# Expert stream of a decoder step: where finished rows are spread, how slot 0 is refilled, and the order of the bias rows

**Trace summary.** The page is one execution under the profiler, slowest core; times in us unless marked ns, Lnnn a source line. Parts: engine busy times, 40 slices in busy tenths (PEclk is TensorE's granted clock), DMA queues, the critical chain, the costliest instruction groups (busy, mean ns, idle before and its releaser), DMA issues.

```text
span 1211.6 us, 15000 instructions
## 1 busy us (share of the span) xinstructions
PE 1147.9 (95%) x5862; PEld 509.1 (42%) x5863; DVE 373.6 (31%) x888; ACT 221.9 (18%) x445; POOL 54.3 (4%) x70
## 2 busy tenths in 40 slices
PE   7999889999999999999999999999999899999997
PEld 5876558864333333333333333333323233333332
DVE  2167871434222313222222222132212121222222
ACT  1237541442111110101010111111110101010102
POOL 2038100000000000000000000000000000000000
PEclk9999999998999999999999999999999999999999
DMA  9336338797999999999999999999999999999994
GB/s 371 102 110 246 141 124 311 278 376 290 397 431 425 428 427 428 428 427 427 428 428 427 428 427 427 428 426 429 427 427 427 428 427 428 427 426 429 427 429 204
DMA packets 44245, 451.92 MB, mean 373 GB/s; under 512 B 5516, under 2 KB 6440, under 8 KB 18055
## 3 DMA queue, kind: packets, MB, share of 16 engines
q1 hardware_dynamic: 41695, 436.94, 86.2%
q0 software_dynamic: 2480, 14.02, 3.0%
HBM read 448.56 MB, written 2.61 MB: 372 GB/s over the span
## 4 chain that ended last, share of the span: by engine, by line
PE 62%; DMA 21%; DVE 12%; ACT 2%; issue 2%; POOL 1%; SPq 0%; DVEq 0%; another core or an unknown queue 0%; ACTq 0%; POOLq 0%
PE psum L1238 21%; DMA mem<-in_w_up_dram 21%; PE psum L1275 16%; PE psum L719 5%; PE psum L1225 3%; PE psum L1013 2%; DVE mem L2202 2%; PE psum L1189 2%; DVE mem L2194 2%; DVE mem L2197 1%; PE psum L1216 1%; ACT mem L1686 1%; DVE mem L1950 1%; DVE mem L2199 1%; PE psum L1203 1%
## 5 line engine op out<-in xcount | busy, mean ns | idle before, releaser
L1238 PE MATMUL psum<-mem 128*64 128x512 f32 x2048 | 457.6, 596 | 14.0 <-DMA mem<-in_w_up_dram 13.4
L1238 PEld LDWEIGHTS psum<-mem 128*64 128x64 f32 x2048 | 142.8, 137 | 304.1 <-issue 274.8
L1275 PE MATMUL psum<-mem 128*64 128x512 f32 x1024 | 236.9, 600 | 0.0
L1275 PEld LDWEIGHTS psum<-mem 128*64 128x64 f32 x1024 | 66.6, 136 | 133.2 <-issue 112.6
L2194 DVE TENSOR_SCALAR mem<-psum 128x512 f32<-128x512 f32 x32 | 22.1, 691 | 275.3 <-PE psum L1238 275.3
L1686 ACT ACTIVATE mem<-mem 128x512 f32<-128x512 f32 x32 | 20.1, 629 | 467.6 <-DVE mem L2194 467.6
L2189 DVE TENSOR_TENSOR mem<-mem,psum 128x528 f32<-128x528 f32 x64 | 45.1, 704 | 130.4 <-PE psum L1225 130.4
L1412 ACT ACTIVATE mem<-psum 128x512 f32<-128x512 f32 (+5 forms) x129 | 62.9, 550 | 105.8 <-PE psum L719 46.1
L1225 PE MATMUL psum<-mem 128*128 128x264 f32 x256 | 65.5, 398 | 0.0
L2179 DVE TENSOR_SCALAR mem<-mem 128x64 f32<-128x64 f32 x99 | 24.9, 309 | 127.0 <-PE psum L1210 99.4
L1181 PE MATMUL psum<-mem 128*64 128x512 f32 x256 | 61.9, 605 | 1.0 <-DVE mem L2110 1.0
(11 more groups left out here) (343 smaller groups left out, 851.6 us busy)
## 6 DMA issues: line engine op xcount, KB each, us to landing
mem<-in_w_up_dram SPq DMA_DIRECT2D x128, 2048.0 KB, 32.7
mem<-in_w_down_dram SPq DMA_DIRECT2D x64, 2048.0 KB, 34.0
mem<-in_w_in_dram SPq DMA_DIRECT2D x8, 868.0 KB, 15.1
mem<-in_cache_mem_k_dram SPq DMA_DIRECT2D x1, 4096.0 KB, 19.9
mem<-in_cache_mem_v_dram SPq DMA_DIRECT2D x1, 4096.0 KB, 14.7
mem<-in_w_o_dram SPq DMA_DIRECT2D x1, 3072.0 KB, 12.1
mem<-in_w_mk_dram SPq DMA_DIRECT2D x2, 1024.0 KB, 7.1
mem<-in_w_mv_dram SPq DMA_DIRECT2D x1, 2048.0 KB, 10.5
```

Source lines behind the costliest of these rows:

```text
L1238: ins = pe.matmul(ps[64 * o:64 * o + 64, :], lhs, w[:, k % 2, g * 1024 + o * 512:g * 1024 + (o + 1) * 512], start=False, stop=(k == 7), sk ...
L1275: ins = pe.matmul(pso[64 * o:64 * o + 64, :], lhs, w[:, k % 4, o * 512:(o + 1) * 512], start=(k == 0), stop=(k == 7), skip_group_check=True)
```

**Starting point.**

- median of three runs: 1212.4 us (1211.68 to 1212.5)
- the profiled execution's own time: 1213.48 us
- its span: 1211.6 us
- TensorE (PE) busy: 1147.9 us, 95%
- VectorE (DVE) busy: 373.6 us, 31%
- ScalarE (ACT) busy: 221.9 us, 18%
- granted TensorE clock, mean: 0.993
- rate of all transfers, slices from 330 us on: 425 to 431 GB/s
- transfers of w_up: 128 of 2048 KB
- transfers of w_down: 64 of 2048 KB

**Task.**

```python
    def expert(acc, xs):
        wu, bu, wd, bd, c = xs
        h = tok @ wu + bu
        gate = jnp.minimum(h[:, :D_FF], SWIGLU_LIMIT)
        up = jnp.clip(h[:, D_FF:], -SWIGLU_LIMIT, SWIGLU_LIMIT)
        act = gate * jax.nn.sigmoid(SWIGLU_ALPHA * gate) * (up + 1.0)
        out = act @ wd + bd
        return acc + c[:, None] * out.astype(jnp.float32), None
```

**Modification.**

- In the loop body, the eight spreading products of an even expert move from its up product to its down product: four after the first half of the down product, four after the second. The even expert behind the loop keeps them in the up product. VectorE's additions and the copies to `outb` are put in the matching order.
- The refill of slot 0 by the body's first use, and by the first use behind the loop, goes as two transfers of 1024 KB; the first is issued when half of the part has been read (`row_read`).
- The very last part also goes as two transfers, with a semaphore of its own for the second.
- The bias rows and the gathering of sample rows stand before the turning of the activations, the turning of the tokens directly behind it; ScalarE copies in that order.
- The spread of row tile 2 (8 rows) into the final sums moves from before the last down product to behind it.

```diff
             load(w_mo_sb, w_mo[0].rearrange("h e n -> e h n"), "w_mo_in")
             wait_filled(sp, "wo", 7)
             load(vm, cache_mem_v[0].rearrange("b (t p) h e -> p b t (h e)", p=P), "vm_in")
+            def load_half(use, e, half, name):
+                o = use % PARTS - 4
+                src = w_down[0, bass.ds(e, 1), o * 512:(o + 1) * 512, :].rearrange("o (p c) n -> p (o c) n", c=4)
+                dst = weights(use).rearrange("p (c n) -> p c n", c=4)
+                sp.dma_start(dst[:, 2 * half:2 * half + 2, :], src[:, 2 * half:2 * half + 2, :]).then_inc(S(name), 16)
+
             def load_part(use, e):
                 part = use % PARTS
                 dst, name = weights(use), f"slot{use % RING}_in"
...
                     n, later = use // PARTS, use + RING
                     if use == 0 or later % PARTS == 0:
                         e = sp.value_load(item_e[0:1, bass.ds(j * BODY + later // PARTS, 1)], min_val=0, max_val=NE - 1)
+                    if use == 0:
+                        sp.wait_ge(S("row_read"), j + 1)
+                        load_half(later, e, 0, "slot0_in")
+                        part_read(j * BODY, 0)
+                        load_half(later, e, 1, "slot0_in")
+                        continue
                     part_read(j * BODY + n, use % PARTS)
                     load_part(later, e)
             e = sp.value_load(item_e[0:1, bass.ds(loops * BODY + 1, 1)], min_val=0, max_val=NE - 1)
-            for use in range(2):
-                part_read(loops * BODY, use)
-                load_part(use + RING, e)
+            sp.wait_ge(S("row_read"), loops + 1)
+            load_half(RING, e, 0, "slot0_in")
+            part_read(loops * BODY, 0)
+            load_half(RING, e, 1, "slot0_in")
+            part_read(loops * BODY, 1)
+            load_half(RING + 1, e, 0, "slot1_in")
+            load_half(RING + 1, e, 1, "last_half_in")
             part_read(loops * BODY, 2)
             load(gain_fin, norm_final.rearrange("(o d) -> o d", o=1).to_broadcast([P, D]), "gain_fin_in")
 
...
 
             def part_here(j, use):
 
-                pe.wait_ge(S(f"slot{use % RING}_in"), j * (16 * BODY * PARTS // RING) + 16 * (use // RING + 1))
+                first = use % RING == 0
+                extra = 16 if first and use >= RING else 0
+                pe.wait_ge(S(f"slot{use % RING}_in"), j * (16 * BODY * PARTS // RING + (16 if first else 0))
+                           + 16 * (use // RING + 1) + extra)
 
             def up_rows(w, g, k):
 
...
                                     start=False, stop=(k == 7), skip_group_check=True)
                 return ins
 
-            def up_product(j, i, n, pair):
+            def finished_rows(n, pair, half):
+
+                if half == 0:
+                    pe.wait_ge(S("rows_out"), n + 1)
+                    pe.wait_ge(S("rows_out2"), n + 1)
+                else:
+                    pe.wait_ge(S("y_added"), pair * 4 + 2)
+                spread_rows(half)
+
+            def up_product(j, i, n, pair, spreads):
 
                 pe.wait_ge(S("xet_copied"), n + 1)
                 for part in range(3):
...
                     for k in (2 * part, 2 * part + 1):
                         for g in range(2):
                             ins = up_rows(w, g, k)
+                        if i == 0 and k == 0:
+                            ins.then_inc(S("row_read"), 1)
                         if k % 2:
                             ins.then_inc(S("part_read"), 1)
-                        if i % 2 == 0 and k == 1:
-                            pe.wait_ge(S("rows_out"), n + 1)
-                            pe.wait_ge(S("rows_out2"), n + 1)
-                            pe.wait_ge(S("st_copied"), pair + 1)
-                            spread_rows(0)
-                        elif i % 2 == 0 and k == 3:
-                            pe.wait_ge(S("y_added"), pair * 4 + 2)
-                            spread_rows(1)
+                            if spreads and part < 2:
+                                finished_rows(n, pair, part)
                 use = i * PARTS + 3
                 part_here(j, use)
                 w = weights(use).rearrange("p (c n) -> p c n", c=2)
...
                 if ks[-1] % 4 == 3:
                     ins.then_inc(S(("part_read", "down_full")[half]), 1)
 
-            def expert(j, i, n, pair):
-
-                up_product(j, i, n, pair)
-                if i % 2 == 0:
+            def expert(j, i, n, pair, early=False):
+
+                up_product(j, i, n, pair, early)
+                if i % 2 == 1 or early:
                     pe.wait_ge(S("y_added"), pair * 4 + 4)
                 gather_prompts(n + 2)
+                pe.wait_ge(S("gate_ready"), n + 1)
+                pe.wait_ge(S("up_clipped"), n + 1)
+                bias_rows()
+                gather_samples()
                 pe.wait_ge(S("act_ready"), n + 1)
                 pe.wait_ge(S("st_copied"), pair + 1)
                 turn_activations()
-                bias_rows()
-                gather_samples()
+                turn_tokens(n + 2)
                 pe.wait_ge(S("actt_copied"), n + 1)
-                down_part(j, i, 0, (0, 1))
-                turn_tokens(n + 2)
-                down_part(j, i, 0, (2, 3))
+                down_part(j, i, 0, (0, 1, 2, 3))
                 if i % 2 == 1:
                     pe.wait_ge(S("gated_ready"), n + 1)
                     turn_slots(gated)
+                elif not early:
+                    pe.wait_ge(S("xet_copied"), n + 2)
+                    finished_rows(n, pair, 0)
                 down_part(j, i, 1, (4, 5, 6, 7))
+                if i % 2 == 0 and not early:
+                    finished_rows(n, pair, 1)
 
             tiles = [(psum[:, 0:1024], 0), (psum[:, 6 * 512:8 * 512], 1), (psum[:, 3 * 512:5 * 512], 2)]
 
...
                     if part == 0:
                         pe.wait_ge(S("gated_ready"), n + 1)
                         turn_slots(gated)
+                        pe.wait_ge(S("y_added"), pair * 4 + 4)
                         turn_residual(0)
                     elif part == 1:
                         turn_residual(1)
...
                 pe.wait_ge(S("act_ready"), n + 1)
                 turn_activations()
                 turn_residual(2)
-                spread_before_last(2)
                 pe.wait_ge(S("actt_copied"), n + 1)
                 down_part(j, 1, 0, (0, 1, 2, 3))
-                down_part(j, 1, 1, (4, 5, 6, 7))
+                down_part(j, 1, 1, (4, 5))
+                pe.wait_ge(S("last_half_in"), 16)
+                down_part(j, 1, 1, (6, 7))
 
             pe.wait_ge(S("expert_bias_in"), 32)
             pe.wait_ge(S("first_esel"), 1)
...
             with pe.Fori(0, loops) as j:
                 for i in range(BODY):
                     expert(j, i, j * BODY + i, j * (BODY // 2) + i // 2)
-            expert(loops, 0, loops * BODY, loops * (BODY // 2))
+            expert(loops, 0, loops * BODY, loops * (BODY // 2), early=True)
             last_expert(loops, loops * BODY + 1, loops * (BODY // 2))
             pe.wait_ge(S("rows_out"), loops * BODY + 3)
             pe.wait_ge(S("st_copied"), loops * (BODY // 2) + 3)
             for ps, r in tiles:
                 w = ROWS[r]
+                if r == 2:
+                    spread_before_last(2)
                 for o in range(2):
                     ins = pe.matmul(ps[0:w, o * 512:(o + 1) * 512], ST_l[64 * o:64 * o + 64, r * P:r * P + w],
                                     outb_l[64 * o:64 * o + 64, :], start=False, stop=True, skip_group_check=True)
...
                     turn_out(ST_l, pair + 1)
                 act.wait_ge(S("gate_ready"), n + 1)
                 act.activation(sig_b, gate_b, ACT.Sigmoid, scale=1.702).then_inc(S("sig_ready"), 1)
+                if not last:
+                    copy_tokens(n + 2)
                 act.wait_ge(S("actt_full"), n + 1)
                 act.activation(actT.rearrange("p c q -> p (c q)"), banks[2], ACT.Copy).then_inc(S("actt_copied"), 1)
                 if not last:
-                    copy_tokens(n + 2)
                     copy_turned(n + 2)
                 if b == 1 and not last:
                     turn_out(ST, pair)
                 if own_rows:
                     act.wait_ge(S("down_full"), n + 1)
+                    if b == 0:
+                        act.wait_ge(S("y_full"), pair * 4 + 4)
                     act.activation(outb[64 * b:64 * b + 64, 512:1024], banks[5][64:128, :], ACT.Copy
                                    ).then_inc(S("rows_out2"), 1)
 
...
             def expert(b, n, pair):
 
                 e = dve.value_load(item_e[0:1, bass.ds(n + 2, 1)], min_val=0, max_val=NE - 1)
-                if b == 0:
-                    for m in range(4):
-                        add_rows(pair, m)
                 activate(n)
                 if b == 1:
                     dve.wait_ge(S("st_full"), pair + 1)
...
```

(7 more changed lines are left out.)

**Predicted.** The prediction took transfers to bound the expert stream, so its dry start counts; 3.7 (stream start) + 0.4 (bias rows) + 0.9 (row tile 2) = 5.0 us saved, giving 1207.5 us, range 1205.3 to 1211.0.

**Outcome.** New time over old: 0.9974, so close to no change.

The changed kernel takes 1209.66 us, the median of ten runs (1207.77 to 1210.64), for 1212.45 us before (ten runs, 1211.1 to 1214.32). The ratio is 0.9974 with a 95% interval of 0.9966 to 0.9982, so it is 2.8 us faster.

A forecast was written before the change was run, and what follows sets the result against it.

The forecast's parts named there:

- What bounds the kernel: Expert stream after 300 us: transfers are the limit, at 425 to 431 GB/s, 4.9 us per part of 2048 KB.
- The stream gains 3.7 us from its start: Start of the expert stream: earlier releases after the dry spell gain about 3.7 us, kept since it never runs dry later.
- the seventh refill: Early in the stream: its end, followed from the releases at 4.9 us per part, moves from 330.2 to 326.5 us.
- The bias rows count 0.4 us at the end: Ahead of the turning: they fill TensorE's 0.5 us wait for VectorE, about 0.3 us per expert; 0.4 us counts.
- Row tile 2's spread gives 0.9 us: End of kernel: its 1.03 us move behind the last down product, beside work of ScalarE and VectorE, giving 0.9 us.
- The last part in two transfers gives almost nothing: End of the stream: the last part lands before TensorE asks for it, so splitting it gives almost nothing.
- The way it could have ended slower: Down product: spreads' new waits cost TensorE 4 us per expert pair, 15 pairs at 1.5 us, about 1230 us; slower 0.05.

**Why the prediction was partly right.**

The main cause of the measured 2.8 us (1212.45 to 1209.66 us) is that the spreads of finished rows no longer stand between the reading of one weight part and the next in the first expert. With that move alone the kernel took 1210.4 us, 2.5 us less than before; with everything changed but that move it took 1212.5 us, half a microsecond less than before. The loop's early releases come sooner, the transfers no longer run short at 300 and at 314 to 318 us, and from there on they run at 427 GB/s to the end, so what they are ahead early they stay ahead. With the move alone the ninth refill landed 2.9 us earlier than before and the last part of `w_up`, 840 us later, 2.6 us earlier: the same move in the later experts added nothing.

- **What bounds the kernel.** The prediction said that the transfers set the time of the stream. Right: the rate from 330 to 1180 us is 427 GB/s in both kernels, TensorE's wait for VectorE and ScalarE at the turning fell from 16.9 to 1.8 us, and its wait for weights rose from 13.4 to 23.3 us.
- **The stream gains 3.7 us from its start.** This is the term that was mis-sized. The transfers from 3 to 62 us after the loop's first product moved at 397 GB/s for 378, which is 2.6 us at 427. Of that, 1.5 us showed in the seventh refill, by which the prediction had counted (43.8 for 45.3), 2.8 in the ninth (53.6 for 56.4), and 2.0 at the last expert's gate product, for which the sum with the bias rows had 4.1. Three things were wrong in it. First, the half part was taken as read 2.7 us into the loop, half of 5.28; the first products ran at the lower clock (granted 0.66 of full speed from 285 to 290 us), and the half was issued at 3.8 us. Second, two transfers of 1024 KB were counted as 2.45 us each, one behind the other without a gap. They landed 3.7 us apart, and the part behind them 6.7 us later, for 4.9 in the full stream; the rate from 292 to 300 us was about 350 GB/s. Third, what is ahead in bytes was taken to be ahead in landings all along, while the landings were ahead by anything from 1.2 to 2.9 us.
- **How the 3.7 us split.** By the prediction's own steps, which had the seventh refill end at 326.5 us, a whole part released at 292.8 us and seven parts of 4.9 us behind each other would end at 327.1. So the half refill was worth 0.6 us and the moved spreads 3.1. The spreads alone gave 2.5. The halves gave nothing at the end: with the refill whole and the rest changed the kernel took 1209.4 us, no more than with halves; with the halves as the only change it took 1212.7 us for 1213.0, since the later dry spells swallow the earlier start.
- **The bias rows count 0.4 us at the end.** Not settled. The new order does take away the wait for VectorE, but in the loop it turns into waiting for weights, and at the end no run isolates it. With the new order and the halves but the spreads put back, the fifth refill was issued 0.6 us sooner (27.7 us into the loop for 28.3) and the rate from 3 to 62 us was 382 GB/s for 378, yet the last gate product came 0.7 us later than before, because its weights landed late.
- **Row tile 2's spread gives 0.9 us.** Right: with this alone the stretch from the last gate product to the end took 22.6 us for 23.5, and in the changed kernel the same; the median of that kernel was 1.0 us lower, which alone would not be clear of the spread of the runs.
- **The last part in two transfers gives almost nothing.** The last down product runs 7.09 us without a wait before and after, so there was nothing for the split to shorten.
- **The way it could have ended slower**, by waits of 4 us per pair inside the down product, did not happen: in the whole trace TensorE shows no idle time ahead of the spreads there.

So the direction, the mechanism (dry spells at the start of a stream that never runs dry again) and the end's term held. The sum was 5.0 us instead of 2.8, and the excess lies in what was counted ahead of the last gate product (4.1 us for 2.0). The range, 1205.3 to 1211.0 us, held the time because it reached down to a gain of 1.4 us, not because its terms had the right size.

**What to carry to other kernels.**

In this kernel, whose long stream is limited by transfers, two places paid: the dry spells before its queue was full, and the work behind the last transfer. One earlier release alone was lost at the next dry spell, so look for the last slice in which the rate dips and ask what holds its release. Splitting a refill into halves is worth trying only if that release is the last one that matters. Judge the result by the bytes moved over a stretch or by several landings; a single landing, here the seventh refill's, can miss half of the gain. And when the part ahead of a loop varies by a clock stretch, compare traces from the loop's first instruction.

**What was not expected of the hardware.**

A transfer of 2048 KB issued into an empty queue took 7.8 us to land, 2.9 us above its 4.9 us in the full stream. Two of 1024 KB issued 1.7 us apart took 5.1 and 7.1 us, so as a pair they landed 8.8 us after the first issue. The Trainium skill, "DMA: Bandwidth & Descriptors", section "Anatomy of one DMA — SWDGE (gpsimd) path", puts the fixed part of a transfer issued by GpSimd at about 2 us; these were issued by SyncE, and their 2.9 us stand above it.

Fewer dry slices don't arrive evenly as earlier landings. The rate rows before and after, summed from 290 to 350 us, differ by (12261 - 11246) x 2 us = 2.03 MB, 4.8 us at 427 GB/s, or 2.7 us without the loop's earlier start (2.1 us); the seventh refill landed only 1.5 us earlier, the ninth 2.8. In between stands the step of the kernel before, in which a transfer lands 6.2 us behind the one ahead and not 4.9. The semaphore's 16 writes for one transfer show it: from the fifth to the eighth refill they stand within 0.35 us of each other, at the ninth the last one stands 1.3 us behind the fifteenth. Such steps of 5.8 to 6.6 us come back in that trace at about +56, +263, +476 and +687 us, and in the changed kernel's at +109, +306, +518 and +740 us, so that between them the landings are mostly ahead by about 2.8 or about 1.4 us, and 2.0 at the end, while the bytes stay the same 2.6 to 2.7 us ahead. The Trainium skill, "DMA: Bandwidth & Descriptors", section "Why a DMA increments its semaphore by 16 and not by 1", says that a transfer is spread over up to 16 engines "that finish independently", so that it has landed when the last of them is done. The trace agrees: at the ninth refill the last of the 16 writes is 1.3 us behind the others. The part that came late with the spreads put back, by the same 6.2 us, fits it. What holds one write back at these places no run here shows.

The clock falls to its lower level at other places in each execution, mostly ahead of the loop (the changed kernel's trace also has 0.83 from 1020 to 1030 us), and the times follow it: of the kernel before, runs took from 1209.5 us (mean granted clock 0.996) to 1214.7 us (0.991).
